# A hybrid attention layer: branch A on 704 key slots, a stacked half tile, V weights split ahead of ZB

## The chip, the cores and the metric

The kernel is one program on the 8 cores of a Trainium2 chip. Each core computes 128 of the 1024 tokens and shares nothing with the others. The metric is the device time of the slowest core in microseconds (us), the median of the runs. The engines are PE (TensorE), DVE (VectorE), ACT (ScalarE), POOL (GpSimd) and SP, which here only issues DMAs.

## The reference, cut to what matters

```python
u = rmsnorm(h, norm_in_gain); proj = u @ w_in          # (1024, 1024) @ (1024, 3524)
qa, ka, va, za, qb, ckv, zb, iq, ik, iw = split_columns(proj)
# branch A: a query sees keys at distances up to (128, step 1), (512, step 4), (2048, step 16)
o_a = dilated_mixture(rope(qa), rope(ka), va)           # 8 heads of 64
y_a = rmsnorm(o_a * silu(za))
# branch B: an indexer picks 256 keys per query, attended through a latent of 128
I[t, s] = sum_h iw[t, h] * relu(iq[t, h] . ik[s]);  sel = top_k(I, 256)
o_b = softmax(qb . kb[sel]) @ ckv[sel] @ w_uv           # 8 heads
y_b = rmsnorm(o_b * silu(zb))
out = rmsnorm(h + concat(y_a, y_b) @ w_out)
```

## The kernel before, in words

**Tokens.** A core owns 128 queries, every second position from 769 on. All 1024 tokens sit in slots: 0 to 511 are positions 512 to 1023 in their order, then come the odd and then the even positions below 512. Branch A uses six tiles of 128 slots (`TA`, `NKA` = 768); branch B uses all.

**Products in three parts.** Each float32 operand is split in a rounded high part (made on ACT: `uhi`, `whi`, `khi`) and the rest as a low part (`ulo` on DVE; `wlo` on POOL, for the chunk of K on DVE). A product is three matmuls, high by high, high by low, low by high (`three`, L841 to L843).

**First stage** (to 37.4 us). For each of 8 slices `k` of the contraction, x and `wfirst` are loaded, split on ACT, DVE and POOL and multiplied for all tokens; ACT squares x and DVE adds the squares up (`xacc`). The rotary angles (`angles`) stand on DVE ahead of it. Behind it PE sums the squares over partitions, DVE forms the means `ms`, POOL the factor `rs`, and everything that leaves PSUM waits for `rs`.

**Units.** The rest of `w_in` comes in chunks of 512 columns (448 for K): K, ZA, ZB, V, QA, QB in the order of `STREAM`. A unit is one chunk times one token tile (6 units for K, 6 for V) or times the own queries, 24 matmuls in 8 steps `k`, in the order of `UNITS`. PE waits, in the first unit of a chunk, for the low part of every slice. The high parts of a chunk are written by ACT into one of two buffers (`CHUNK_SET`), once PE has finished the chunk that was there (`CHUNK_BEFORE`). Each engine's program is written out by hand in one order, and an engine waits in place: on POOL the low parts (`lows`) alternate with the rotations of keys (`rope_key`); on ACT the high parts (`highs`) alternate with emptying PSUM (`evac`). A load may start when the low part six slots back is done.

**Index search.** Between K units PE transposes the index keys and multiplies them (`idx_scores`), ACT applies relu, DVE adds the score and then finds each query's 256th largest score bit by bit: 31 steps of about 2 us on DVE, with some work of other parts put between them (`DUTY_AT`).

**Attention.** `key_turn` transposes K, ACT and POOL split it, then per head of branch A: `scores` on PE, `mask` on DVE (with the table `strip`), `exps` on ACT, `p_turn` on PE, copies of the transposed weights on ACT and DVE (`p_copy`), `values` on PE. Branch B and the output projection follow.

Of the kernel before, what the change touches and what calls it, by code (L numbers as in the profile page):

```python
# [61 lines left out]
OWN = slice(QPOS0 - (SEQ - NEAR), NEAR, 2)  # L62
# [6 lines left out]
STREAM = [C_K, C_ZA, C_ZB, C_V, C_QA, C_QB, C_OUT0, C_OUT1]  # L69
CHUNK_SET = {C_FIRST: 1, C_K: 0, C_ZA: 1, C_ZB: 1, C_V: 1, C_QA: 0, C_QB: 0, C_OUT0: 1, C_OUT1: 0}  # L70
# [5 lines left out]
UNITS = [("F", 0), ("K", 0), ("K", 1), ("K", 2), ("ZA", 0), ("K", 3), ("K", 4), ("ZB", 0), ("K", 5),  # L76
         ("V", 0), ("V", 1), ("QA", 0), ("V", 2), ("V", 3), ("QB", 0), ("V", 4), ("V", 5)]
# [3 lines left out]
CHUNK_BEFORE = {C_ZA: C_FIRST, C_ZB: C_ZA, C_V: C_ZB, C_QA: C_K, C_QB: C_QA, C_OUT0: C_V}  # L81
# [58 lines left out]
DUTY_AT = {9: [("clo",)], 20: [("kbT", 0), ("kbT", 1)], 26: [("qa",)]}  # L140
# [3 lines left out]
def hybrid_layer(nc, xt, xrows, wfirst, wkeys, wrest, cols, pos, bits, strip_in, caus_in, g_kv_in, g_ik_in,  # L144
# [21 lines left out]
    with ctx:  # L166
# [250 lines left out]
        def _(pool):  # L417
            g = nc.gpsimd
            inv = np.float32(THETA) ** (-np.arange(0, ROT, 2, dtype=np.float32) / np.float32(ROT))
            for j in range(HALF):  # L420
# [1156 lines left out]
```

## Time and profile before

| what | value |
|---|---|
| median of 3 runs | 215.34 us (214.9 to 235.77) |
| the profiled execution | 214.87 us |
| its span, core 1, the longest of 8 | 213.1 us (the others 210.9 to 212.1) |
| PE busy | 195.1 us, 92% of the span |
| DVE, ACT, POOL busy | 165.8, 135.5, 117.6 us |
| PE's idle time before its first matmul | 7.9 us |
| PE's last product ends at about | 204.8 us |

The profile was taken on core 1. Of 3 runs one was disturbed (235.77). A row of a timeline gives start and duration in us, then engine, source line, operation, what it writes from what, the shapes and the count, and in brackets the idle time ahead of it and what ended that. The matmuls are pipelined: what one costs is the distance to the start of the next, shorter than its duration.

### The profile page before, as it was taken

What the parts mean: (1) busy time and instruction counts of PE and PEld (TensorE: products, weight loads), DVE (VectorE), ACT (ScalarE), POOL (GpSimd) and SP (SyncE); (2) the same over time, 40 slices, a digit from 0 to 9 for tenths busy, and PEclk for the clock granted to TensorE, in tenths of its full rate; (3) what the DMA queues carried; (4) which work ended last, traced back from release to release, by engine and by line L of the source; (5) the groups of instructions that cost most, each with busy time, mean ns of one, the idle gap of its engine ahead of it and who ended that gap; (6) DMA issues with size and microseconds to landing.
All of it is one profiled execution on the core that took longest, in us unless ns stands there. A gap on an engine that the chain in (4) does not pass through costs nothing. (4 is left out here: it accounts for less than half of the span.)

```text
span 213.1 us, 3365 instructions; the slowest of 8 cores (210.9 to 213.1 us)
## 1 busy us (share of the span) xinstructions
PE 195.1 (92%) x1122; PEld 169.7 (80%) x1122; DVE 165.8 (78%) x374; ACT 135.5 (64%) x280; POOL 117.6 (55%) x138
## 2 busy tenths in 40 slices
PE   0399999999899999989999999999999999899980
PEld 0399999999688989858877888888899898788750
DVE  4388999585289999999999998729998797835452
ACT  2579999177486675625555344858676989934232
POOL 2224431548927897999999957332661402862011
PEclk9999999999999999999999999999999999999998
DMA  4999895813840573694641650000652110620002
GB/s 75 272 300 299 255 290 178 223 63 66 185 146 0 116 197 87 191 246 144 209 122 42 181 175 0 5 0 0 137 181 80 49 49 3 124 73 3 2 0 98
DMA packets 13681, 25.91 MB, mean 122 GB/s; under 512 B 2272, under 2 KB 3424, under 8 KB 13664
## 3 DMA queue, kind: packets, MB, share of 16 engines
q1 hardware_dynamic: 13664, 25.70, 43.4%
q8 instruction: 9, 0.15, 0.3%
q14 instruction: 8, 0.07, 0.1%
HBM read 25.17 MB, written 0.52 MB: 121 GB/s over the span
## 5 line engine op out<-in xcount | busy, mean ns | idle before, releaser
L436 POOL TENSOR_TENSOR wlo<-wraw,whi 128x512 fp32r<-128x512 f32 x56 | 73.3, 1339 | 32.3 <-ACT whi L563 30.4
L841 PE MATMUL psum<-whi,uhi 128*128 128x512 f32 (+1 forms) x128 | 50.3, 393 | 0.8 <-POOL wlo L436 0.8
L842 PE MATMUL psum<-wlo,uhi 128*128 128x512 f32 (+1 forms) x128 | 49.0, 383 | 0.0
L843 PE MATMUL psum<-whi,ulo 128*128 128x512 f32 (+1 forms) x128 | 49.0, 382 | 0.0
L563 ACT ACTIVATE whi<-wraw 128x512 fp32r<-128x512 f32 (+1 forms) x62 | 36.2, 623 | 12.1 <-DMA wraw<-wrest 11.7
L1314 DVE TENSOR_SCALAR_CACHE_REDUCE hits<-score,cand 128x1024 uint8<-128x1024 f32 x31 | 39.4, 1270 | 0.0
L841 PEld LDWEIGHTS psum<-whi,uhi 128*128 128x128 f32 x128 | 24.3, 189 | 6.0 <-POOL wlo L436 2.4
L843 PEld LDWEIGHTS psum<-whi,ulo 128*128 128x128 f32 x128 | 24.2, 189 | 4.0
L842 PEld LDWEIGHTS psum<-wlo,uhi 128*128 128x128 f32 x128 | 24.3, 190 | 3.5
L478 POOL TENSOR_TENSOR flo<-fraw,fhi 128x516 fp32r<-128x516 f32 x8 | 10.8, 1350 | 19.8 <-ACT fhi L600 19.8
L1156 DVE TENSOR_TENSOR plo<-psum,phi 128x512 fp32r<-128x512 f32 x16 | 10.6, 687 | 7.1 <-ACT phi L573 4.2
L841 PE MATMUL psum<-fhi,uhi 128*128 128x256 f32 (+1 forms) x50 | 14.2, 284 | 0.1
L843 PE MATMUL psum<-fhi,ulo 128*128 128x256 f32 (+1 forms) x50 | 14.0, 281 | 0.0
L842 PE MATMUL psum<-flo,uhi 128*128 128x256 f32 (+1 forms) x50 | 14.0, 280 | 0.0
L573 ACT ACTIVATE phi<-psum 128x512 fp32r<-128x512 f32 x16 | 9.5, 601 | 6.8 <-PE psum L836 6.7
L1379 DVE CUSTOM_DVE_ANT_0 sm_a<-psum,strip 128x768 f32<-128x768 f32 x8 | 7.6, 958 | 6.1 <-PE psum L843 5.9
L1031 PE MATMUL psum<-va,pt 128*128 128x128 f32 x96 | 12.0, 275 | 0.0
L1031 PEld LDWEIGHTS psum<-va,pt 128*128 128x128 f32 x96 | 11.4, 192 | 0.1
L1379 DVE CUSTOM_DVE_ANT_0 sm<-psum,score 128x1024 f32<-128x1024 f32 x8 | 9.6, 1221 | 2.2 <-PE psum L1011 2.1
L535 POOL TENSOR_TENSOR klo<-kraw,khi 128x512 fp32r<-128x512 f32 (+1 forms) x8 | 8.0, 1016 | 5.7 <-ACT kraw L578 5.6
L723 ACT ACTIVATE sm<-sm,shift 128x1024 f32<-128x1024 f32 x8 | 9.2, 1151 | 2.7 <-DVE shift L1379 2.7
L836 PEld LDWEIGHTS psum<-ident,sm 128*128 128x128 f32 x64 | 8.7, 172 | 1.8 <-issue 0.5
(234 smaller groups left out, 459.4 us busy)
## 6 DMA issues: line engine op xcount, KB each, us to landing
wraw<-wrest SPq DMA_DIRECT2D x56, 256.0 KB, 3.6
xraw<-xt SPq DMA_DIRECT2D x7, 512.0 KB, 7.3
fraw<-wfirst SPq DMA_DIRECT2D x8, 258.0 KB, 6.0
wraw<-wkeys SPq DMA_DIRECT2D x6, 224.0 KB, 6.2
xraw<-xt SPq DMA_DIRECT2D x2, 256.0 KB, 5.4
caus<-caus SPq DMA_DIRECT2D x1, 512.0 KB, 6.0
h<-xrows SPq DMA_DIRECT2D x1, 512.0 KB, 6.3
fgain<-fgain SPq DMA_DIRECT2D x1, 512.0 KB, 6.2
```

What stands on the lines that cost most here:

```text
L436: g.tensor_tensor(split_of(c, 1)[:, k, 0:CHUNK_W[c]], raw, hi, ALU.subtract).then_inc(s_wlo, 1)
L478: g.tensor_tensor(flo[:, k, :], fraw[:, k % NX, :], fhi[:, k, :].bitcast(F32), ALU.subtract)\
L563: a.activation(split_of(c, 0)[:, k, 0:CHUNK_W[c]], raw, ACT.Copy).then_inc(s_whi, 1)
L573: ins = a.activation(dst, src, ACT.Copy, **({"scale": scales[n]} if scales else {}))
L723: a.activation(v, v, ACT.Exp, bias=shift[:, i:i + 1], scale=-1.0, accum_out=denom[:, i:i + 1]).then_inc(s_ex, 1)
L841: te.matmul(dst, xh, wh, start=first, stop=False, **kw)
L842: te.matmul(dst, xh, wl, start=False, stop=False, **kw)
L843: return te.matmul(dst, xl, wh, start=False, stop=last, **kw)
L1031: ins = te.matmul(values_a(head), pt[:, head % 2, j * P:(j + 1) * P], va[:, j, head * HD:head * HD + P], start=(j == 0), stop=(j == TA - 1))
L1156: ins = v.tensor_tensor(dst, src, hi.bitcast(F32), ALU.subtract)
L1314: return v.tensor_scalar(hits[:, :], score[:, :], threshold, None, ALU.is_ge, ALU.add, accum_out=cnt[:, 0:1])
L1379: v.tensor_tensor_reduce(out=dst, in0=score_banks(i)[:, 0:n], in1=(strip if i < HA else score)[:, :], scale=-SCALE, scalar=3e38, op0=ALU.a ...
```

## The change

Slots 0 to 511 now hold, inside the core, the even positions first and then the odd ones (`even_first`, `in_halves`). Of the even ones the first 64 (positions 512 to 638) lie further than 128 from every query and at an odd distance, so branch A never needs them. Their place in `uhi` takes the low part of the other 64 tokens of that tile. Tile 0 so holds low parts over high parts of 64 tokens, and its K and V units are 16 matmuls (high and low weights) in place of 24. For K, a product with `fold` (two identities side by side, added) sums both halves as it transposes; for V, the transposed weights of those 64 slots are copied onto both halves of the partitions. Branch A then has 704 slots (`NA`), scored as two matmul groups of 352 columns.

Around it: the stream is K, ZA, V, QA, ZB, QB; ZB uses buffer 0, the same as QA and QB; units, rotations and duties have a new order; the zeroing of `qahi` and `qalo` goes from POOL to ACT; `angles` goes behind the first stage and covers ten columns; the load of positions goes behind the fourth pair of x loads, with four small ones more; `strip` is reordered by three copies on DVE (a new duty).

```diff
-STREAM = [C_K, C_ZA, C_ZB, C_V, C_QA, C_QB, C_OUT0, C_OUT1]
-CHUNK_SET = {C_FIRST: 1, C_K: 0, C_ZA: 1, C_ZB: 1, C_V: 1, C_QA: 0, C_QB: 0, C_OUT0: 1, C_OUT1: 0}
+STREAM = [C_K, C_ZA, C_V, C_QA, C_ZB, C_QB, C_OUT0, C_OUT1]
+CHUNK_SET = {C_FIRST: 1, C_K: 0, C_ZA: 1, C_ZB: 0, C_V: 1, C_QA: 0, C_QB: 0, C_OUT0: 1, C_OUT1: 0}
-UNITS = [("F", 0), ("K", 0), ("K", 1), ("K", 2), ("ZA", 0), ("K", 3), ("K", 4), ("ZB", 0), ("K", 5),
-         ("V", 0), ("V", 1), ("QA", 0), ("V", 2), ("V", 3), ("QB", 0), ("V", 4), ("V", 5)]
+UNITS = [("F", 0), ("K", 1), ("K", 2), ("K", 3), ("ZA", 0), ("K", 4), ("K", 0), ("K", 5),
+         ("V", 1), ("V", 0), ("QA", 0), ("V", 2), ("ZB", 0), ("V", 3), ("QB", 0), ("V", 4), ("V", 5)]
-CHUNK_BEFORE = {C_ZA: C_FIRST, C_ZB: C_ZA, C_V: C_ZB, C_QA: C_K, C_QB: C_QA, C_OUT0: C_V}
+CHUNK_BEFORE = {C_ZA: C_FIRST, C_V: C_ZA, C_QA: C_K, C_ZB: C_QA, C_QB: C_ZB, C_OUT0: C_V}
-DUTY_AT = {9: [("clo",)], 20: [("kbT", 0), ("kbT", 1)], 26: [("qa",)]}
+DUTY_AT = {9: [("clo",)], 16: [("kbT", 0), ("kbT", 1)], 19: [("strip",)], 24: [("qa",)]}
...
-            sp.dma_start(posr[:, :], pos).then_inc(s_pos, 16)
             for k in range(KT):
...
+                if k == NX - 1:
+                    sp.dma_start(posr[:, :], pos).then_inc(s_pos, 16)
+                    for e in range(2):
+                        for half in (V_HALF, K_HALF):
+                            sp.dma_start(posn[half, e, :], pos[e:P:2, :]).then_inc(s_pos, 16)
...
             lows(C_ZA)
-            rope_key(0)
             pool.wait_ge(s_csq, T)
...
+            lows(C_V, 0, 4)
             rope_key(1)
-            lows(C_ZB)
             rope_key(2)
-            rope_key(3)
-
-            lows(C_V)
+            lows(C_V, 4)
+            lows(C_QA)
...
-            lows(C_QA)
-            rope_key(4)
-            rope_key(5)
-
-            pool.wait_ge(s_tr, USE_AT[("kbT", 1)] + 1)
-            for q in (qahi, qalo):
-                g.memset(q[:, :, :, :].bitcast(F32), 0.0).then_inc(s_pad, 1)
+            for t in KEY_ORDER[2:-1]:
+                rope_key(t)
...
+            lows(C_ZB)
             rope_query("QA", 1)
             lows(C_QB)
+            rope_key(KEY_ORDER[-1])
             rope_query("QB", 2)
...
             highs(C_ZA, 0, 1)
-            evac("K", 0)
+            a.activation(uhi[:, :, 0:HALFT], ulo[:, :, HALFT:P].bitcast(F32), ACT.Copy).then_inc(s_stacked, 1)
+            evac("K", 1)
...
+                if t == 0 and kind in ("K", "V"):
+                    c = UNIT_CHUNK[kind]
+                    hi, lo, w = split_of(c, 0), split_of(c, 1), CHUNK_W[c]
+                    pe.wait_ge(s_stacked, 1)
+                    pe.wait_ge(s_pev, n - 2)
+                    for k in range(KT):
+                        te.matmul(psum[:, unit_bank(n), 0:w], uhi[:, k, 0:P], hi[:, k, 0:w], start=k == 0, stop=False)
+                        ins = te.matmul(psum[:, unit_bank(n), 0:w], uhi[:, k, 0:P], lo[:, k, 0:w], start=False,
+                                        stop=k == KT - 1)
+                    ins.then_inc(s_proj, 1)
+                    return
...
+                te.matmul(tbank(name)[:, P:P + HALFT], ka[:, 0, cols], fold[:, :], start=True, stop=True)                    .then_inc(s_tr, 1)
...
-                    for cols in (slice(0, 512), slice(512, NKA)):
-                        ins = three(dst[:, cols], qahi[:, p, e, :], qalo[:, p, e, :], khi[:, p, cols], klo[:, p, cols],
-                                    True, True)
+                    for n in range(2):
+                        cols = slice(n * (NA // 2), (n + 1) * (NA // 2))
+                        ins = three(dst[:, n * 512:n * 512 + NA // 2], qahi[:, p, e, :], qalo[:, p, e, :],
+                                    khi[:, p, cols], klo[:, p, cols], True, True)
...
-                v.scalar_tensor_tensor(ulo[:, k, 0:512], x[:, 0:512], gain, uhi[:, k, 0:512].bitcast(F32),
+                v.scalar_tensor_tensor(in_halves(ulo[:, k, 0:NEAR]), even_first(x[:, 0:NEAR]), gain,
+                                       in_halves(uhi[:, k, 0:NEAR]).bitcast(F32),
...
-            angles()
             dve.wait_ge(s_cols, 16)
             for k in range(KT):
                 first_split(k)
                 add_square(k)
+            angles()
             for k in range(KT // 2):
                 k_low(k)
...
-                v.tensor_copy(pt[:, head % 2, 512:NKA], tbank(name)[:, 0:NKA - 512]).then_inc(s_fv, 1)
+                b = tbank(name)
+                v.tensor_copy(pt[:, head % 2, 512:5 * P], b[:, 0:P])
+                for lanes in (V_HALF, K_HALF):
+                    ins = v.tensor_copy(pt[lanes, head % 2, 5 * P:NKA], b[V_HALF, P:2 * P])
+                ins.then_inc(s_fv, 1)
```

On DVE, at the end of the first stage, the order was (`xacc` are the squares added up, `wlo` here the low part of K's weights, `ms` the means):

```order
L1224 TENSOR_TENSOR xacc<-psum,xacc 128x512 x2
L1230 TENSOR_TENSOR wlo_95<-wraw,whi_93 128x448 x4
L1245 TENSOR_SCALAR ms<-psum 128x8
L1246 TENSOR_SCALAR ms<-psum 128x1
L1230 TENSOR_TENSOR wlo_95<-wraw,whi_93 128x448 x2
```

and it is now:

```order
L1280 TENSOR_TENSOR xacc<-psum,xacc 128x512 x2
L1235 CAST post<-posr 128x9
L1237 CAST post<-posn 64x4 x2
L1238 CAST post<-posn 128x1
L1239 TENSOR_TENSOR ang<-post,freq 128x80
...
L1255 TENSOR_SCALAR ang_153<-ang_153 128x80
L1286 TENSOR_TENSOR wlo_97<-wraw,whi_95 128x448 x4
L1301 TENSOR_SCALAR ms<-psum 128x8
L1302 TENSOR_SCALAR ms<-psum 128x1
L1305 TENSOR_SCALAR ms<-psum 64x1 x2
```

Fifteen small instructions of the angles now stand between the last squares and the low parts of K, and so ahead of the means.

On POOL, from the third chunk of low parts to the fifth, the order was (`wlo` low parts of a chunk: of V, then QA, then QB; `kb` the keys of branch B, `ka` of branch A, a rotation is four instructions of which the first stands here):

```order
L436 TENSOR_TENSOR wlo_96<-wraw,whi_94 128x512 x8
L451 TENSOR_TENSOR ropeA<-kb,cosd 128x256
...
L436 TENSOR_TENSOR wlo_95<-wraw,whi_93 128x512 x8
L451 TENSOR_TENSOR ropeA<-ka,cosd 128x128
...
L451 TENSOR_TENSOR ropeA<-ka,cosd 128x128
...
L522 MEMSET qahi 128x1024
L522 MEMSET qalo 128x1024
L451 TENSOR_TENSOR ropeA<-qraw,cosd 128x128
...
L436 TENSOR_TENSOR wlo_95<-wraw,whi_93 128x512 x8
```

and it is now (QA, then ZB, then QB):

```order
L465 TENSOR_TENSOR wlo_97<-wraw,whi_95 128x512 x8
L480 TENSOR_TENSOR ropeA<-kb,cosd 128x256
...
L480 TENSOR_TENSOR ropeA<-ka,cosd 128x128
...
L480 TENSOR_TENSOR ropeA<-ka,cosd 128x128
...
L480 TENSOR_TENSOR ropeA<-ka,cosd 128x128
...
L465 TENSOR_TENSOR wlo_97<-wraw,whi_95 128x512 x8
L480 TENSOR_TENSOR ropeA<-qraw,cosd 128x128
...
L465 TENSOR_TENSOR wlo_97<-wraw,whi_95 128x512 x8
L480 TENSOR_TENSOR ropeA<-ka,cosd 128x128
```

Three key rotations and that of `kb` now stand between the low parts of QA and those of ZB, one key rotation goes behind QB, and all three chunks are in one buffer.

## Rows read from the trace of the kernel before

**Rows 1.** The page, part 1: busy time, share and instructions of each engine.

```profile
PE 195.1 (92%) x1122; PEld 169.7 (80%) x1122; DVE 165.8 (78%) x374; ACT 135.5 (64%) x280; POOL 117.6 (55%) x138
```

**Rows 2.** Stretches of core 1: us, busy PE, PEld, DVE, ACT, POOL, PEclk, DMA, GB/s.

```profile
65.80:88.60 22.80, 22.80 (x121) 20.80 (x120) 21.70 (x54) 15.24 (x31) 20.71 (x25) 1.00 0.45 113
88.60:95.40 6.80, 6.23 (x25) 4.27 (x24) 6.41 (x19) 2.55 (x5) 6.80 (x7) 1.00 0.97 265
95.40:125.40 30.00, 29.56 (x133) 23.77 (x132) 28.53 (x73) 14.20 (x25) 27.71 (x33) 1.00 0.50 150
143.10:171.70 28.60, 28.43 (x206) 25.77 (x204) 26.12 (x43) 22.04 (x41) 11.78 (x8) 1.00 0.30 86
```

**Rows 3.** Single units, PE alone: us, PE busy, PEclk, DMA, GB/s.

```profile
65.80:70.70 4.90, 4.90 (x26) 1.00 0.00 2
95.40:100.95 5.55, 5.55 (x26) 1.00 0.47 146
101.70:107.90 6.20, 5.97 (x27) 1.00 0.71 210
```

**Rows 4.** Timeline of PE: two matmuls of 256 columns, and the index product.

```profile
29.32 0.28 PE L842 MATMUL psum<-flo,uhi 128*128 128x256 f32 x1
29.43 0.28 PE L843 MATMUL psum<-fhi,ulo 128*128 128x256 f32 x1
...
58.16 0.50 PE L931 MATMUL psum<-ikhi,iqst 128*128 128x512 f32 x1 [0.88 <-DVE score L1307]
```

**Rows 5.** Timeline of DVE: first and last of 12 angle instructions, K's low parts, means.

```profile
2.94 0.17 DVE L1183 CAST post<-posr 128x9 f32<-128x9 int32 x1 [1.96 <-DMA posr<-pos]
...
5.64 0.20 DVE L1200 TENSOR_SCALAR ang<-ang 128x72 f32<-128x72 f32 x1
...
35.10 2.21 DVE L1230 TENSOR_TENSOR wlo<-wraw,whi 128x448 fp32r<-128x448 f32 x4
39.59 0.17 DVE L1245 TENSOR_SCALAR ms<-psum 128x8 f32<-128x8 f32 x1 [2.27 <-PE psum L896]
```

**Rows 6.** Timeline of SP: the load of positions, ahead of the first of x.

```profile
1.17 0.42 SPq L358 DMA_DIRECT2D posr<-pos  x1
```

**Rows 7.** Timeline of POOL: the factor rs, low parts, rotations.

```profile
39.90 2.13 POOL L443 TENSOR_TENSOR rs<-ms,neg_half 128x9 f32<-128x9 f32 x1 [7.26 <-DVE ms L1246]
...
48.67 10.01 POOL L436 TENSOR_TENSOR wlo<-wraw,whi 128x512 fp32r<-128x512 f32 x8 [1.41 <-DVE ikdup L1291]
...
66.93 0.46 POOL L451 TENSOR_TENSOR ropeA<-ka,cosd 128x128 f32<-128x128 f32 x1
...
68.62 5.06 POOL L436 TENSOR_TENSOR wlo<-wraw,whi 128x512 fp32r<-128x512 f32 x4
...
94.48 0.75 POOL L451 TENSOR_TENSOR ropeA<-kb,cosd 128x256 f32<-128x256 f32 x1
...
97.02 10.05 POOL L436 TENSOR_TENSOR wlo<-wraw,whi 128x512 fp32r<-128x512 f32 x8
...
113.87 10.06 POOL L436 TENSOR_TENSOR wlo<-wraw,whi 128x512 fp32r<-128x512 f32 x8
```

**Rows 8.** Timeline of ACT: a late weight slice; from V2's end to QB's slices 4, 5.

```profile
56.10 0.63 ACT L563 ACTIVATE whi<-wraw 128x512 fp32r<-128x512 f32 x1 [2.75 <-DMA wraw<-wrest]
...
113.61 0.69 ACT L633 ACTIVATE va<-psum,rs 128x512 f32<-128x512 f32 x1 [2.72 <-PE psum L843]
...
115.77 1.15 ACT L563 ACTIVATE whi<-wraw 128x512 fp32r<-128x512 f32 x2
```

**Rows 9.** Groups of DVE by form: busy us, mean ns of one, idle ahead.

```profile
L1379 DVE CUSTOM_DVE_ANT_0 sm_a<-psum,strip 128x768 f32<-128x768 f32 x8 | 7.6, 958 | 6.1 <-PE psum L843 5.9
...
L1212 DVE SCALAR_TENSOR_TENSOR tlo<-xraw,gains,thi 128x256 fp32r<-128x256 f32 x8 | 3.8, 475 | 0.0
...
L1388 DVE COPY pt<-psum 128x256 f32<-128x256 f32 x8 | 3.4, 420 | 0.0
...
L1167 DVE SCALAR_TENSOR_TENSOR iklo<-psum,ikcol,ikhi 128x256 fp32r<-128x256 f32 x2 | 0.9, 476 | 0.0
```

More of the change, by code:

```diff
@@ L61 @@
 NKA = TA * P
-OWN = slice(QPOS0 - (SEQ - NEAR), NEAR, 2)
+HALFT = P // 2
+NA = NKA - HALFT
+OWN = slice(NEAR - P, NEAR)
+OWN_SLOTS = slice(QPOS0 - (SEQ - NEAR), NEAR, 2)
 FIRSTW = HD + LAT + HD + IH * HD + IH
@@ L137, in rounded, with even_first, in_halves @@
     return sum(e == "V" and m[0] != "P" for m, e in USES[:USE_AT[name] + 1])
-DUTY_AT = {9: [("clo",)], 20: [("kbT", 0), ("kbT", 1)], 26: [("qa",)]}
+def even_first(v):
+    return v.rearrange("p (j two) -> p two j", two=2)
+def in_halves(v):
+    return v.rearrange("p (a c) -> p a c", a=2)
+V_HALF, K_HALF = slice(0, HALFT), slice(HALFT, P)
+KEY_ORDER = [t for kind, t in UNITS if kind == "K"]
+DUTY_AT = {9: [("clo",)], 16: [("kbT", 0), ("kbT", 1)], 19: [("strip",)], 24: [("qa",)]}
 TIE_STEPS = 7
@@ L694, in _ @@
                 part_high(("kbT", n), *natural(kbhi, ("kbT", n), n))
-            evac("QA", 0)
+            highs(C_ZB, 2, 6)
+            for q in (qahi, qalo):
+                a.activation(q[:, :, :, :].rearrange("p n e q -> p (n e) q"),
+                             ident[:, :].unsqueeze(1).to_broadcast([P, HA, P]), ACT.Copy, scale=0.0).then_inc(s_pad, 1)
+            evac("V", 2)
+            highs(C_ZB, 6)
+            evac("ZB", 0)
             highs(C_QB, 0, 4)
-            evac("V", 2)
+            evac("V", 3)
             def q_high(lanes, e):
@@ L710, in key_high @@
                     act.wait_ge(s_proj, UNIT_AT["QB", 0] + 1)
-                for n, cols in enumerate((slice(0, 512), slice(512, NKA))):
+                    act.wait_ge(s_sorted, 3)
+                for n, cols in enumerate((slice(0, 512), slice(512, NA))):
                     name = ("K", p, n)
@@ L935, in key_turn @@
                 pe.wait_ge(s_rk, TA)
-                pairs = [ka[:, t, p * P:(p + 1) * P] for t in range(TA)]
-                turn(("K", p, 0), pairs[0:4])
-                turn(("K", p, 1), pairs[4:TA])
+                cols = slice(p * P, (p + 1) * P)
+                turn(("K", p, 0), [ka[:, t, cols] for t in range(1, TA - 1)])
+                name = ("K", p, 1)
+                bank_free(name)
+                te.matmul(tbank(name)[:, 0:P], ka[:, TA - 1, cols], ident[:, :], start=True, stop=True,
+                          is_transpose=True)
+                te.matmul(tbank(name)[:, P:P + HALFT], ka[:, 0, cols], fold[:, :], start=True, stop=True)                    .then_inc(s_tr, 1)
             def doubled(v):
@@ L950, in idx_query @@
                 turn(("iq",), [own_i[:, j * HD:(j + 1) * HD] for j in range(IH)])
-            unit("K", 0)
-            unit("K", 1, {6: idx_query})
-            unit("K", 2, {1: idx_keys, 5: lambda: [idx_scores(n) for n in range(4)]})
+            unit("K", 1)
+            unit("K", 2, {6: idx_query})
+            unit("K", 3, {1: idx_keys, 5: lambda: [idx_scores(n) for n in range(4)]})
             for n in range(4, 6):
@@ L957, in _ @@
             unit("ZA", 0, {2: lambda: [idx_scores(n) for n in range(6, 2 * IH)]})
-            unit("K", 3)
             unit("K", 4)
+            unit("K", 0)
+            unit("K", 5)
             pe.wait_ge(s_ckvn, T)
@@ L1016, in p_turn @@
                 v = sm_a[head % SM_A // 2][:, head % 2, :]
-                tiles = [v[:, j * P:(j + 1) * P] for j in range(TA)]
+                tiles = [v[:, j * P:min((j + 1) * P, NA)] for j in range(TA)]
                 turn(("P", head, 0), tiles[0:4])
@@ L1162, in ik_low @@
                 if n == 0:
[L1163 removed]
+                    parts = [(even_first(iklo[:, NEAR:SEQ]), in_halves(b), even_first(ikhi[:, NEAR:SEQ]))]
                 else:
[L1165 to L1167 removed]
+                    parts = [(iklo[:, cols], src, ikhi[:, cols]) for cols, src in
+                             ((slice(1, NEAR, 2), b[:, 0:256]), (slice(0, NEAR, 2), b[:, 256:512]))]
+                for dst, src, hi in parts:
+                    ins = v.scalar_tensor_tensor(dst, src, g, hi.bitcast(F32),
                                                  ALU.mult, ALU.subtract)
@@ L1321, in duty @@
                         .then_inc(s_clo, 1)
+                elif name[0] == "strip":
+                    dve.wait_ge(s_strip, 32)
+                    for first, slots in ((0, slice(2 * P, NEAR, 2)), (P, slice(1, NEAR, 2)), (5 * P, slice(P, 2 * P, 2))):
+                        n = (slots.stop - slots.start + 1) // 2
+                        v.tensor_copy(strip[:, first:first + n], stripn[:, slots]).then_inc(s_sorted, 1)
                 elif name[0] == "kbT":
```

145 lines of the change are left out of this document (79 added, 66 removed).

## The prediction

> **What bounds the kernel now.** I read the page first: PE is busy 92% of the span [rows 1]. A share alone says little, so I cut the span in stretches [rows 2]. Between 65.8 and 88.6 us PE is busy in all of 22.80 us, and so it is nearly everywhere from the first stage to 204.8 us. What leaves PE's program can leave the time, if PE doesn't wait instead. The same rows show who is next: POOL is busy 20.71 of 22.80, all 6.80 and 27.71 of 30.00 us. From 65.8 to 124 us POOL has nearly no slack either, and one stretch shows both: V0, the first unit of a chunk, took 6.80 us from 88.6 to 95.4, where V1 took 5.55 [rows 2, 3]. PE waited 1.25 us in it for low parts. QA0 took 6.20, so 0.65 of waiting [rows 3], and V2 with the wait behind it about 0.35: 2.25 us of waits in all. The question is whether POOL delivers earlier when PE has less to do.
>
> I take prices from distances of starts: a unit of 24 matmuls is 5.55 us at 512 columns (0.231 each), 4.87 at 448 (0.203) [rows 3]; one of 256 columns is 0.115 [rows 4]. On POOL a slice of low parts is 1.26 (four in 5.06), a key rotation 1.69 (66.93 to 68.62), that of kb 2.54 (94.48 to 97.02) [rows 7].
>
> **The change part by part, against the profiled execution (214.87 us; span 213.1, 1.8 around it; the median shown, 215.34, is 0.5 more).**
>
> *Matmuls that go.* K0 loses 8 of 448 columns: 8 x 0.203 = 1.6 us. V0 loses 8 of 512: 1.85. Scores of branch A: per head 3 x (0.231 + 0.115) = 1.04 become 6 of 352 columns, which lie between 0.115 and 0.231 and by the straight line at 0.159, so 0.95; 8 heads give 0.7. Transposes of keys: 4 times, a product in float32 (two passes) for one transpose and one more go, between nothing and 0.2 each; I take 0.11, +0.45. The sum of squares has one product more, 0.2, beside the angles.
>
> *The head.* Before, DVE computed the angles while x was still on its way (12 instructions from 2.94 to 5.84 [rows 5]). They cost nothing there. Now 15 stand behind the last squares at 35.10: 2.9 + 3 x 0.2 = 3.5 us, then the four low parts of K (2.2), then the means. DVE sat idle 2.27 us ahead of the means for PE's sums [rows 5], and that idle time takes up only part. The load of positions no longer stands ahead of x, worth its slot on the queue, 1.17 to 1.64 = 0.45 [rows 6]; the five small loads fall in a gap of the queue. So the means come at 35.10 - 0.45 + 3.5 + 2.2 = 40.35 and with four small instructions (0.3) end at 40.7, where rs began at 39.90 [rows 7]; rs has ten columns for nine, +0.2. Everything that waits for rs is 1.05 us late. PE itself isn't, for K1 needs the first low part at 38.8 and starts at about 39.1. What is late next: the index keys, and behind them POOL's low parts of ZA, which started on them at 48.67 [rows 7]; with them the last slice of ZA, which ACT got at 56.10 after 2.75 us of waiting, its slot being freed by POOL [rows 8]; behind it on ACT stands relu, behind relu the scores on DVE, and PE waited 0.88 us for those at 58.16 [rows 4]. There it is paid: **+1.05** (0.6 to 1.6, if the loads or rs differ). The search on DVE shifts as much and takes the strip copies, 0.75; it still ends a microsecond before PE has the first scores.
>
> *From ZA to QB.* Let T be ZA's end, 65.8 before; QB ended at T + 59.6. I follow both engines. POOL starts V at T + 1.35 (the high part has to be there), four slices, two rotations (K1's, which was done in idle time before, now stands here), four slices: T + 14.9. QA's high parts wait until K5 has left their buffer: start at 15.7, four slices to 20.8. The other four stand on ACT behind the copies of kb, and those behind PE's V1 and kb products (21.2): POOL goes on at 22.8, to 27.85. Then kb 2.5, three key rotations 5.05: 35.4. ZB's eight slices: 45.5. PE meanwhile, with 3.45 fewer us of matmuls and without the old waits, is done with V2 at T + 36.7 (before at 47.9: less ZB 5.55, less 3.45, less 2.25). It runs through ZB at POOL's pace and ends at 45.5 + 0.85 = 46.35, where unhindered it would end at 42.3: **a wait of 4 us inside ZB**. V3 ends at 51.9. QB's high parts need ZB's buffer free and evacuated; POOL does four slices by 51.9 and waits for the other four, for on ACT these stand behind the emptying of V3 and the rounding of qa. Before, that took from V2's end (113.5) to 116.3 with 0.3 of waiting in it [rows 8], so 2.5 us: T + 54.4, four slices 59.5, QB ends at 60.35. Cover that holds ACT's two zeroings of q (about 1 us each): ZB's own wait for POOL. Sum: 60.35 - 59.6 = **+0.75**; the 5.7 us freed are waited away. Bounds: POOL with none of its waits for ACT would end QB at 55.2, -4.4; PE unhindered at 54.0, -5.6; a slice at 1.38, as once at 88.6, +2.
>
> *Attention.* Scores -0.7, key transposes +0.45. On DVE a mask of 704 for 768 saves 0.07 of 0.96, but the copy of 256 columns (0.42, next start 0.34 later) [rows 9] becomes three of 128 columns. Between one column (0.15) and 256 each costs about 0.2 to the next start: +0.3 per head. DVE is busy 26.12 of 28.60 us there [rows 2] and late in heads 3 to 5 by the rank steps; at 153 PE already waits 0.3 for such a copy. Three copies and four shorter masks later it is 0.6 more, and PE comes 0.35 earlier: **+0.95** (0 to 1.5), afterwards DVE has idle time. The Trainium skill (Perfetto Trace Analysis, Optimizing Scalar/DVE Operations) says a DVE instruction on PSUM costs about 125 ns of access beside its columns. By that two more instructions a head would be 0.25, and the sum 0.2 lower.
>
> Sum: +1.05 + 0.75 - 0.7 + 0.45 + 0.95 = **+2.5**: 217.4 us against 214.87, 1.2% slower. Since it is to stand against the median of other runs I forecast **217.4**. Two versions of this kernel nearer than 2% can't be told apart by these verdicts; I call that no change.
>
> **Rivals.**
>
> *R1, the waits don't come back.* ACT's order costs POOL nothing (shorter emptying, PE later than I think), and POOL alone sets the pace: -4.4 in place of +0.75, so 212.2; with PE wholly unhindered 211.0. For it: PE is saved 3.45 us for sure and POOL 1.9 of zeroing. Against: POOL's work ahead of ZB is counted row by row, and all three chunks in one buffer can't be split ahead. 0.22 in all, of which 0.05 at 211.0.
>
> *R2, the first stage slows.* x is read with a step of two elements by ACT and DVE. DVE is dense there, 2.98 us a slice beside PE's 3.2. Were a strided element twice the price, DVE would lose 0.55 a slice (256 elements more are 0.28, [rows 9] and the 512 form at 0.75), of which 0.2 is hidden: 8 x 0.35 = 2.8, so 220.2, slower by over 2%. It decides from 0.2 us a slice on. Against it: the strided iklo took 476 ns where the packed tlo took 475 [rows 9]. 0.08.
>
> *R3, PE's clock.* Waiting for POOL in each step of ZB and QB, PE is busy only 60% of those 15 us. If the clock fell for it from 2.4 to 1.2 GHz, V3's 24 matmuls would take 0.23 us more each, 5.5 us in all, while QB's would mostly hide in its waits: about 222.5. The granted clock stayed 1.00 through the five waits between 88.6 and 95.4 [rows 2]. The Trainium skill (TensorE: Matmul & The Clock Gate, Part 1) has only two levels and a fall after idleness, which would make this one possible. The rows bear it out little: 0.04.
>
> *R4, DVE becomes the bound in branch A.* If small copies across partitions cost as much as the whole one (0.34 each, +0.7 a head), 8 heads give up to 4 us: 220.5. 0.06.
>
> **How the numbers follow.** The forecast (215.5 to 219.3) has 0.60. R1 reaches down to 212 and R2 and R4 up to 220.5. The range 212.2 to 220.2 leaves out the ends of R1, R2, R4 and R3, under 2 in 10. Faster by over 2% is below 211.0: 0.04. Slower by over 2% is above 219.6: R2, R3, R4 in part and the forecast's tail, 0.14. No change: 0.82.
>
> **What the profile would show.** Right: rs starts at about 40.8; PE waits 2 us for the score on DVE near 58 to 59; ZA ends near 66.9; QB ends near 127; the rows of POOL's low parts have as their wait ACT's high parts ahead of QA's fifth and QB's fifth slice; PE's waits for low parts rise from 0.8 us in its list to 4 or more, in ZB above all, and V0 takes 3.7. Wrong: QB ends ahead of 124 (R1), the first stage ends after 38 (R2), a clock below 1.00 behind 110 us (R3), or PE waits over 2 us for pt (R4).

## The result, and the profile after

The changed kernel took **218.12 us** (median of four runs, 216.88 to 219.66) against 215.12 for the kernel before in the same comparison: ratio **1.0135, 95% interval 1.0087 to 1.0183**. That is slower, by less than the 2% that the prediction called a change. The forecast was 217.4 in a range of 212.2 to 220.2. The profiled execution took 219.04 us; its span is 217.2 on core 3, the slowest, while the median of its eight cores is 214.8 (before: 213.1 on the slowest, 211.9 on the median). Ratios are made of executions in which both dies run at about the full granted clock; one kernel below ran at a mean of 0.85 to 0.87 on all eight cores each time, and its time is not used.

Stretches of core 3 from the end of ZA on (us, busy PE, PEld, DVE, ACT, POOL, PEclk, DMA, GB/s): K4 to V2, ZB, V3, QB with the turn ahead of it, then to the first scores of branch A, then branch A.

```profile
68.50:105.30 36.80, 36.80 (x186) 31.99 (x185) 34.98 (x88) 24.11 (x47) 32.35 (x43) 1.00 0.44 133
105.30:114.50 9.20, 7.41 (x25) 3.94 (x24) 8.88 (x21) 2.31 (x4) 9.20 (x9) 1.00 0.67 191
114.50:120.10 5.60, 5.60 (x25) 4.46 (x24) 5.28 (x14) 2.77 (x5) 4.66 (x7) 1.00 0.40 113
120.10:128.70 8.60, 7.08 (x30) 4.65 (x29) 8.23 (x19) 3.95 (x7) 6.87 (x7) 1.00 0.59 178
128.70:136.50 7.80, 7.80 (x47) 6.59 (x45) 7.37 (x21) 4.24 (x10) 4.99 (x9) 1.00 0.12 40
136.50:175.70 39.20, 38.13 (x262) 34.69 (x261) 33.33 (x73) 28.78 (x56) 17.12 (x14) 1.00 0.20 62
```

The first stretch is 36.8 us in which PE never waits; before, V0 and QA each held a wait [rows 2, 3]. ZB takes 9.2 us where a unit of 24 matmuls takes 5.55 [rows 3]: 3.6 of waiting, with POOL busy in every microsecond. QB takes 8.6 with the turn ahead of it, 2.6 of it waiting, and here POOL has idle time too (6.87 of 8.60). The list of waits of that core says for whom (waiter, waited for, us in all, times, longest):

```profile
PEld psum L873 <- POOL wlo L465: 8.1, 11, 1.1
...
PE psum L873 <- POOL wlo L465: 3.2, 10, 0.7
```

PE's own 3.2 us are less than the 3.6 + 2.6 that the distances of starts give, since PE counts as busy until a matmul's modelled end; the weight load, which runs ahead, shows more (8.1). POOL from the key rotations ahead of ZB to the end of QB's low parts, from its timeline (start, us, engine, line, form, count, idle ahead and who ended it):

```profile
98.57 0.47 POOL L480 TENSOR_TENSOR ropeA<-ka,cosd 128x128 f32<-128x128 f32 x1
...
100.26 0.47 POOL L480 TENSOR_TENSOR ropeA<-ka,cosd 128x128 f32<-128x128 f32 x1
...
101.96 0.46 POOL L480 TENSOR_TENSOR ropeA<-ka,cosd 128x128 f32<-128x128 f32 x1
...
103.66 10.01 POOL L465 TENSOR_TENSOR wlo<-wraw,whi 128x512 fp32r<-128x512 f32 x8
113.64 0.50 POOL L480 TENSOR_TENSOR ropeA<-qraw,cosd 128x128 f32<-128x128 f32 x1
...
116.09 5.04 POOL L465 TENSOR_TENSOR wlo<-wraw,whi 128x512 fp32r<-128x512 f32 x4 [0.86 <-ACT whi L587]
122.82 5.01 POOL L465 TENSOR_TENSOR wlo<-wraw,whi 128x512 fp32r<-128x512 f32 x4 [1.69 <-ACT whi L587]
```

Three rotations stand ahead of ZB's eight slices, which start 35.2 us behind ZA's end. In QB POOL waits twice for ACT's high parts.

The head, on the same core: DVE no longer waits for PE's sums ahead of the means (2.27 us before [rows 5]), and rs starts at 41.04 (39.90 before [rows 7]).

```profile
38.35 2.22 DVE L1286 TENSOR_TENSOR wlo<-wraw,whi 128x448 fp32r<-128x448 f32 x4
40.49 0.16 DVE L1301 TENSOR_SCALAR ms<-psum 128x8 f32<-128x8 f32 x1
...
41.04 2.41 POOL L472 TENSOR_TENSOR rs<-ms,neg_half 128x10 f32<-128x10 f32 x1 [8.61 <-DVE ms L1305]
```

PE itself is late too. From the first product of the sum of squares to K1's first it takes 2.44 us, where it took 1.94 to the first product of its first K unit before; the prediction had counted 0.2 more and let it vanish beside the angles. Core 0 before, and core 0 of the changed kernel:

```profile
36.89 1.95 PE L894 MATMUL psum<-ones,xacc 128*128 128x128 f32 x16
...
38.83 0.45 PE L841 MATMUL psum<-whi,uhi 128*128 128x448 f32 x1
```

```profile
36.40 1.99 PE L927 MATMUL psum<-ones,xacc 128*128 128x128 f32 x16
...
38.84 0.45 PE L873 MATMUL psum<-whi,uhi 128*128 128x448 f32 x1
```

PE paid the rest at the fifth score product, and then something came that the prediction had put elsewhere. PE's timeline on core 3 (0.88 of waiting stood there before [rows 4]):

```profile
59.14 0.50 PE L977 MATMUL psum<-ikhi,iqst 128*128 128x512 f32 x1 [1.55 <-DVE score L1365]
...
61.01 0.63 PE L875 MATMUL psum<-whi,ulo 128*128 128x512 f32 x1
61.44 0.63 PE L873 MATMUL psum<-whi,uhi 128*128 128x512 f32 x1
```

and the same place as stretches, where PEclk stands behind POOL's count:

```profile
61.00:64.00 3.00, 3.00 (x9) 2.34 (x7) 1.48 (x3) 1.25 (x4) 0.00 (x0) 0.50 0.42 128
64.00:68.40 4.40, 4.40 (x20) 3.57 (x19) 3.80 (x10) 3.33 (x18) 0.82 (x2) 0.99 0.00 0
```

A granted clock of 0.50 is the lower of the two levels, 1.2 GHz: seven products stand 0.43 us apart in place of 0.23. That is about 1.4 us on this core; the other 1.1 us by which its ZA ends later than the median core's come with its longer wait. Of the other seven cores six show no such products, and core 6 shows the lower level in the first stage alone, behind a gap of 2.24 us between two starts:

```profile
14.00:16.00 2.00, 1.75 (x8) 1.75 (x9) 2.00 (x5) 2.00 (x5) 0.30 (x2) 0.54 1.00 336
```

Its sum of squares starts 1.2 us behind the median core's, but its ZA ends with theirs. As a run is as long as its slowest core, it shows in the time: of the four runs, the two in which some core has a mean clock of 0.985 or less took 219.04 and 219.66, the two without took 217.20 and 216.88.

**Where the time went**, by medians over the eight cores of each profile: ZA ends 1.55 us later (64.43 to 65.98); from there to QB's end 0.5 more (59.6 to 60.2); from QB's end to the first scores 0.4 more; the heads of branch A 0.4 more (38.84 to 39.26); the rest the same. Sum 2.85, from 211.9 to 214.8.

### The profile page after: what moved, and what is told of

The parts are those of the page before. It is cut to its first block, busy times and chain, and to the rows that moved or that the text cites. A ratio compares the mean times of both kernels' runs of the same rounds, so it can differ in the third digit from the quotient of the medians.

```text
span 217.2 us, 3381 instructions; the slowest of 8 cores (213.0 to 217.2 us)
## 1 busy us (share of the span) xinstructions
PE 195.4 (90%) x1112; PEld 167.9 (77%) x1112; DVE 171.0 (79%) x398; ACT 137.4 (63%) x285; POOL 115.4 (53%) x137
## 4 chain that ended last, share of the span: by engine, by line
PE 34%; POOL 7%; DVE 5%; issue 3%; ACT 2%; POOLq 0%
POOL wlo L465 7%; PE psum L868 7%; PE psum L873 6%; PE psum L874 6%; PE psum L875 6%; PE psum L1081 4%; PE psum L1061 2%; PE psum L1060 2%; DVE zb L1520 1%; DVE rank L1423 1%; PE psum L1147 1%; DVE pt L1457 1%; DVE plo L1207 1%; ACT qahi L597 1%; ACT hg L842 0%
## 5 line engine op out<-in xcount | busy, mean ns | idle before, releaser
L873 PE MATMUL psum<-whi,uhi 128*128 128x512 f32 (+1 forms) x112 | 45.2, 404 | 3.3 <-POOL wlo L465 3.2
L874 PE MATMUL psum<-wlo,uhi 128*128 128x512 f32 (+1 forms) x112 | 43.4, 388 | 0.0
L875 PE MATMUL psum<-whi,ulo 128*128 128x512 f32 (+1 forms) x112 | 43.4, 387 | 0.0
L587 ACT ACTIVATE whi<-wraw 128x512 fp32r<-128x512 f32 (+1 forms) x62 | 35.4, 621 | 6.3 <-DMA wraw<-wrest 6.3
L873 PEld LDWEIGHTS psum<-whi,uhi 128*128 128x128 f32 x112 | 21.2, 189 | 11.3 <-POOL wlo L465 8.1
L875 PEld LDWEIGHTS psum<-whi,ulo 128*128 128x128 f32 x112 | 21.3, 190 | 3.9
L874 PEld LDWEIGHTS psum<-wlo,uhi 128*128 128x128 f32 x112 | 21.2, 190 | 3.0
L1262 DVE SCALAR_TENSOR_TENSOR ulo<-xraw,gains,uhi 128x512 fp32r<-128x512 f32 x8 | 9.0, 1124 | 5.8 <-ACT uhi L622 5.8
L868 PEld LDWEIGHTS psum<-ident,sm 128*128 128x128 f32 x64 | 9.6, 203 | 1.5 <-issue 0.5
L1445 DVE CUSTOM_DVE_ANT_0 sm_a<-psum,strip 128x704 f32<-128x704 f32 x8 | 7.0, 890 | 4.5 <-PE psum L875 4.3
```

The lines of the kernel that those rows point to most:

```text
L587: a.activation(split_of(c, 0)[:, k, 0:CHUNK_W[c]], raw, ACT.Copy).then_inc(s_whi, 1)
L868: ins = te.matmul(b[0:v.shape[1], j * P:(j + 1) * P], v, ident[:, :], start=True, stop=True, is_transpose=True)
L873: te.matmul(dst, xh, wh, start=first, stop=False, **kw)
L874: te.matmul(dst, xh, wl, start=False, stop=False, **kw)
L875: return te.matmul(dst, xl, wh, start=False, stop=last, **kw)
```

## Experiments

The theory, in three parts: (A) the head is late because DVE has 3.5 us more work where it had 2.3 idle; (B) the matmuls saved come back as waits for POOL in ZB and QB; (C) the three small copies cost PE about 1 us. The rival to B is the prediction's own first rival turned round: that the waits are no bound of POOL's work but follow from two written orders, of POOL and of ACT.

### POOL's order: `e2_rotations_behind_zb`

```diff
-            for t in KEY_ORDER[2:-1]:
-                rope_key(t)
+            rope_key(3)
...
             lows(C_ZB)
+            rope_key(4)
             rope_query("QA", 1)
-            lows(C_QB)
+            lows(C_QB, 0, 4)
+            rope_key(0)
+            lows(C_QB, 4)
```

> The changed kernel, with POOL's key rotations 4 and 0 no longer ahead of ZB's low parts but behind them and in the middle of QB's. Theory (the 3.6 us that PE waits in ZB come from POOL's fixed order, three rotations of 1.69 ahead of ZB's eight low parts): ZB's low parts start 3.4 us earlier, as soon as ACT has their high parts; PE's wait in ZB shrinks from 3.6 to about 0.3; QB's second half is then bound by ACT's high parts behind the emptying of V3, so QB ends 2 to 3.4 earlier and the time falls by 2 to 3 us. Rival (as the prediction has it, POOL's total work up to QB is the bound and a reorder only moves the wait from ZB to QB): QB's end moves by under 0.7 and the time by as much. Second rival: the end of QB moves, but DVE's search, which ends at 135 to 137 us, then holds back the masks and the gain is under 1 us.

Measured: ratio to the kernel before 1.0025 (0.9983 to 1.0067), so about 1.1% below the changed kernel, if the two ratios are divided. POOL on core 1, where ZA ends at 64.4:

```profile
96.31 10.07 POOL L465 TENSOR_TENSOR wlo<-wraw,whi 128x512 fp32r<-128x512 f32 x8 [0.26 <-ACT whi L589]
...
109.83 5.06 POOL L465 TENSOR_TENSOR wlo<-wraw,whi 128x512 fp32r<-128x512 f32 x4
```

ZB's low parts start 31.9 us behind ZA's end; in the changed kernel it was 35.2. QB ends 2.2 earlier behind ZA's end (58.0), and the first scores come 2.2 earlier (65.8 for 68.0). On core 1 PE's wait in ZB falls from 3.6 to 0.5, while the one in QB grows from 2.6 to 3.6: 1 us of the wait moved, the rest came back. The rival that only moves the wait (under 0.7) is out. In this profile, cores 5 and 7 fall to 1.2 GHz in QB, the place that the prediction's third rival named. It costs them 0.5 to 0.7 us at QB's end, about half of what the slow products take; the rest hides in QB's waits. Core 7:

```profile
120.00:124.00 4.00, 3.74 (x10) 2.62 (x10) 3.86 (x8) 0.00 (x0) 3.92 (x6) 0.57 0.69 177
```

### ACT's order: `e3_qb_highs_early`

```diff
-            highs(C_QB, 0, 4)
+            highs(C_QB, 0, 6)
             evac("V", 3)
...
-            highs(C_QB, 4)
+            highs(C_QB, 6)
```

> The changed kernel; on ACT the fifth and sixth high part of QB stand ahead of the emptying of V3 and the rounding of qa, not behind them. Theory (PE's wait of 2.6 us in QB comes from ACT's order): POOL starts QB's fifth slice 1.6 us earlier, QB ends 1.6 to 2.5 earlier, and the time falls by about as much. Rival (POOL's total work is the bound): POOL waits 0.86 + 1.65 us for ACT in QB, so no more than 1.6 can come back, and less if the slots of raw weights are then late.

Measured: ratio 1.0043 (1.0017 to 1.007). POOL does QB's eight slices in one piece; its second wait of 1.6 us for ACT is gone:

```profile
112.75 10.07 POOL L465 TENSOR_TENSOR wlo<-wraw,whi 128x512 fp32r<-128x512 f32 x8 [0.86 <-ACT whi L587]
```

QB ends 58.5 behind ZA's end, 1.65 earlier: the wait for ACT that POOL had, to a tenth. The prediction's step that ACT's order sets QB's second half is shown.

### Both orders: `e9_pool_and_act_order`

```diff
-            for t in KEY_ORDER[2:-1]:
-                rope_key(t)
+            rope_key(3)
...
             lows(C_QB)
-            rope_key(KEY_ORDER[-1])
+            for t in KEY_ORDER[3:]:
+                rope_key(t)
...
-            highs(C_QB, 0, 4)
+            highs(C_QB, 0, 6)
...
-            highs(C_QB, 4)
+            highs(C_QB, 6)
...
-            unit("V", 4, {2: lambda: key_turn(0), 6: lambda: key_turn(1)})
+            unit("V", 4, {6: lambda: key_turn(0)})
+            key_turn(1)
```

> The changed kernel with both orders changed: POOL does ZB's low parts behind one key rotation, then the query's, QB's eight slices and only then the other three key rotations; ACT has two more high parts of QB ahead of V3's emptying; PE's first key transposes stand at V4's slice 6 in place of 2. Theory (both waits, 3.6 in ZB and 2.6 in QB, are waits for an order and not for POOL's total work): QB ends 4.5 to 5 us earlier than 60.2 behind ZA's end, and the first scores 2.2 to 4 us earlier than 67.9 behind it (they then wait for POOL's rotations and K's low parts); the time falls by 2.2 to 3, as DVE's search, 3.2 us ahead of its third mask, allows. Rival (POOL's work is the bound): the first scores come no earlier than with the rotations moved alone, 65.8 behind ZA's end.

Measured: **213.51 us against 215.06, ratio 0.9933 (0.9904 to 0.9962)**: it beats the kernel before, by 0.7%, under the 2% line but clear of its interval, and the changed one by about 2% (0.9933 over 1.0135). Core 0, where ZA ends at 66.5; ZB, V3, QB, and from QB's end to the first scores:

```profile
103.20:109.30 6.10, 5.82 (x25) 4.35 (x24) 5.81 (x16) 2.18 (x4) 6.10 (x7) 1.00 0.68 210
109.30:114.90 5.60, 5.60 (x25) 4.46 (x24) 5.35 (x16) 3.81 (x7) 4.71 (x7) 1.00 0.37 116
114.90:121.80 6.90, 6.48 (x29) 4.79 (x28) 6.53 (x18) 2.91 (x5) 6.89 (x7) 1.00 0.68 206
121.80:130.70 8.90, 7.91 (x46) 6.58 (x44) 8.47 (x21) 4.12 (x10) 7.60 (x17) 1.00 0.14 48
```

ZB takes 6.1 for 9.2 and QB 6.9 with its turn for 8.6. QB ends 55.3 behind ZA's end, 4.9 earlier, near the 55.2 that the prediction had put as a bound for POOL with none of its waits for ACT. That they meet is chance: here two rotations (3.4) went behind QB and one wait for ACT (1.6) is gone, while POOL's others stay. The first scores come 3.75 earlier (64.2): 1.1 us stay behind as a new wait, since two key transposes now stand close together and the second needs a bank that ACT empties. The row names it:

```profile
PE psum L868 <- ACT kraw L602: 1.0, 1, 1.0
```

DVE's search did not become the bound; its third mask still waited for PE:

```profile
140.38 0.89 DVE L1446 CUSTOM_DVE_ANT_0 sm_a<-psum,strip 128x704 f32<-128x704 f32 x1 [2.44 <-PE psum L875]
```

### The old order of chunks: `e6_old_order`

```diff
-STREAM = [C_K, C_ZA, C_V, C_QA, C_ZB, C_QB, C_OUT0, C_OUT1]
+STREAM = [C_K, C_ZA, C_ZB, C_V, C_QA, C_QB, C_OUT0, C_OUT1]
...
-         ("V", 1), ("V", 0), ("QA", 0), ("V", 2), ("ZB", 0), ("V", 3), ("QB", 0), ("V", 4), ("V", 5)]
+         ("V", 1), ("V", 0), ("QA", 0), ("V", 2), ("V", 3), ("QB", 0), ("V", 4), ("V", 5)]
```

(ZB stands between K0 and K5; POOL's and ACT's lists and three steps of DVE's search duties follow it.)

> The changed kernel, with the old order of chunks: ZB ahead of V, in the second weight buffer, so that V, QA and QB follow as in the kernel before; the stacked half tile, 704 slots and the late angles stay. Theory (the 5.7 us that PE no longer works or waits ahead of V2 come back as waits because POOL is the bound from ZA's end to QB, whatever the order): the end of QB lies within 1 us of the changed kernel's (60.2 after ZA's end), with the waits in V1 (4 us or more, since its three products a slice take 0.7 and POOL delivers one in 1.25) and before QB in place of ZB, and the time is the same within 0.5%. Rival (the reorder is what loses the gain, as three chunks through one buffer make ZB and QB wait for it in turn): QB ends 2 us or more earlier and the kernel is faster than both.

Measured: ratio 1.0191 (1.0161 to 1.0222). By medians the first scores come 67.8 behind ZA's end, for 68.0: the same, as expected. What stands between is not what was expected. PE waits about 2 us in V1 where 4 or more were expected, about 2.4 in QA, and not at all for low parts in QB (core 2). QB ends 1.5 earlier, more than the 1 that the theory allowed, and PE then waits 1.1 us for qalo, which DVE writes at a later search step here. All three runs compared had one core at a mean clock of 0.984 or 0.985; in the profile it is core 5, at 1.2 GHz in ZA, behind a gap of 2.41 us between two starts of matmuls:

```profile
60.30:62.70 2.40, 2.40 (x7) 1.83 (x6) 1.86 (x4) 1.72 (x5) 0.00 (x0) 0.50 0.63 209
```

So moving the chunks changes the first scores by 0.2 us, that new wait included. Since POOL's duties moved with the chunks, this run can't say which piece of the old order is worth what.

### The small copies: `e4_half_tile_doubled_by_pe`

```diff
-                turn(("P", head, 1), tiles[4:TA])
...
+                te.matmul(b[:, 0:P], tiles[4], ident[:, :], start=True, stop=True, is_transpose=True)
+                te.matmul(b[V_HALF, P:2 * P], tiles[5], ident[:, :], start=True, stop=True, is_transpose=True)
+                te.matmul(b[K_HALF, P:2 * P], tiles[5], ident[:, :], start=True, stop=True).then_inc(s_tr, 1)
...
-                v.tensor_copy(pt[:, head % 2, 512:5 * P], b[:, 0:P])
-                for lanes in (V_HALF, K_HALF):
-                    ins = v.tensor_copy(pt[lanes, head % 2, 5 * P:NKA], b[V_HALF, P:2 * P])
-                ins.then_inc(s_fv, 1)
+                v.tensor_copy(pt[:, head % 2, 512:NKA], b[:, 0:2 * P]).then_inc(s_fv, 1)
```

> The changed kernel, with the transposed half tile doubled by PE (one ordinary product with the identity into the upper 64 partitions, about 0.14 us a head) so that DVE copies 256 columns once instead of three copies. Theory (the three copies cost PE about 0.95 us in all by making it wait for pt): DVE's copy falls from 0.75 to 0.42 per head, PE's wait for pt (1.0 us in the changed kernel) goes, PE gets 1.1 us of products: between 0.5 faster and 0.5 slower, so no change in the time. Rival (the copies hold back masks and through them exps and scores beyond the named wait): 1 us or more faster.

Measured: 220.31 us in a single execution, without a ratio, beside 214.4 to 215.8 of the kernel before. PE's wait for pt (1.0 us in the changed kernel, longest 0.8) is gone from the list, but branch A's heads take 42.3 us for 39.3. The extra product was mis-sized. PE's timeline of one head:

```profile
147.25 0.43 PE L1073 MATMUL psum<-ident,sm_a 128*64 128x128 f32 x2
147.62 1.60 PE L1085 MATMUL psum<-va,pt 128*128 128x128 f32 x12
```

From the first row's start to the next is 0.37 us, and the six transposes of a head, 0.66 in the changed kernel (147.40 to 148.06 on core 1), become 1.12: 0.46 a head in place of 0.14, with the values' products 0.1 longer. Eight heads make 4.4, less the 1.0 of waits: 3.4, of which 3.0 show. So the named wait of 1.0 goes, and at most 0.4 came back beside it; the rival's further gain does not show. As PE is 0.55 slower per head here, which gives DVE that much slack, the run does not rule out a hidden cost.

### The head: `e1_angles_ahead` and `e8_means_earlier`

```diff
-                if k == NX - 1:
-                    sp.dma_start(posr[:, :], pos).then_inc(s_pos, 16)
...
+            a.dma_start(posr[:, :], pos).then_inc(s_pos, 16)
+            for e in range(2):
+                for half in (V_HALF, K_HALF):
+                    a.dma_start(posn[half, e, :], pos[e:P:2, :]).then_inc(s_pos, 16)
...
+            angles()
             dve.wait_ge(s_cols, 16)
```

> The changed kernel, with the angles' 15 instructions on DVE again ahead of the first stage and the five small loads of positions on ACT's queue, ahead of its first instruction. Theory (the head is 1.05 us late because the angles stand between the last squares and the means, and PE pays for it as its wait ahead of the fifth score product): rs starts 1.0 to 1.4 us earlier than in the changed kernel (median of its cores 41.2), the longest wait ahead of the fifth score product falls from 1.6 to about 0.6 us, ZA ends 1.0 earlier on the median core, the low parts of V, QA and ZB start as much earlier, and the time falls by 1.0; by up to 1.6 more on a core whose clock no longer falls after that wait. Rival 1 (the delay of rs is hidden, or another engine's turn sets the wait): rs earlier, ZA's end the same, time the same. Rival 2 (five loads on ACT's queue delay its first copies): the first stage starts later and eats the gain.

Neither the theory's gain nor quite the rival's loss. DVE, on core 1:

```profile
9.73 0.17 DVE L1234 CAST post<-posr 128x9 f32<-128x9 int32 x1 [8.77 <-DMA posn<-pos]
```

The last of the five small loads landed at 9.7 us, behind x and the first weights; until past 13 DVE did angles while PE waited 3.1 for the first low part of x. The first stage ended 6 us late, its second half at a granted clock of 0.88. Why the clock stayed low in every execution of this kernel (235.13 to 236.06 us) is open. The run says nothing on the head's term; it shows that with loads this late the angles hold the first stage up.

```diff
+            k_low(0)
             angles()
-            for k in range(KT // 2):
-                k_low(k)
...
-            for k in range(KT // 2, KT):
+            for k in range(1, KT):
```

> The changed kernel; on DVE only the first low part of K stands ahead of the angles, the other three behind the means (the first try at the angles put them ahead of the first stage, where their loads came too late and held it up; here nothing ahead of the last squares changes). Theory (the means are late because angles and four low parts stand ahead of them): rs starts 1.2 to 1.6 us earlier than in the changed kernel (median of its cores 41.2), the fifth score product's wait falls below 0.6 on every core, ZA ends about 1.0 earlier, no core shows 1.2 GHz in ZA, and the time falls by 1 us (2.5 where a core would have lost its clock). Rival (the wait is set by ACT's or POOL's own work behind rs, or K's low parts now hold up PE's K1): ZA's end moves by under 0.3 and so does the time.

Measured: 218.44 us, ratio 1.0207 (1.0166 to 1.0249): no gain. On core 0:

```profile
40.08 0.17 DVE L1300 TENSOR_SCALAR ms<-psum 128x8 f32<-128x8 f32 x1 [1.41 <-PE psum L931]
...
40.59 2.78 DVE L1286 TENSOR_TENSOR wlo<-wraw,whi 128x448 fp32r<-128x448 f32 x5
...
51.45 3.79 POOL L465 TENSOR_TENSOR wlo<-wraw,whi 128x512 fp32r<-128x512 f32 x3 [1.41 <-DVE ikdup L1348]
```

The means wait for PE's sums again, and rs starts 1.2 us earlier on the median core (39.97 for 41.2). But ZA's low parts start 10.8 behind rs where it was 9.06, because DVE has the other low parts between the means and the index keys. PE also waits for the second of them in K1 (0.99 us between two starts that else stand 0.20 apart). ZA ends 29.5 behind the start of the sums for 28.8. The theory that the means' place alone sets the head falls. Two readings stay, and the run does not separate them: DVE's whole work between its last squares and the index keys, and the 0.8 us that PE itself loses in K1. Giving K's first low parts to POOL, idle for 8.6 us in the changed kernel there, would test the first and was not run.

### All of it: `e7_all_orders`

The edits of the fastest version and of the last run together.

> The changed kernel with the orders of the last run and K's last three low parts behind the means. Theory (head and ZB/QB waits are independent terms that add): the time is that of the run with POOL's and ACT's orders less 1 us, 1% or more below the kernel before; what is late next is DVE's search, so the third mask no longer waits for PE. Rival (DVE's search is the bound once QB is early, and it starts at the scores of the index, so only the head's term counts for it): the gain is the head's alone beyond the first 3 us.

Measured: 214.49 us, ratio 1.0013 (0.9981 to 1.0045), 1 us slower than without the head's edit. From ZA's end to the first scores it is 64.25, as there; ZA's end behind the sums 29.5, as in the run before. The terms do add, but one has the wrong sign. Four of twelve runs have a core at 0.986 or less and take 215.4 to 216.5; the others 214.1 to 214.9.

## Why the prediction came out as it did

- **Head, +1.05: late DVE work held as a cause, the size was low.** rs came 1.1 to 1.4 late and was paid at the score product, as said (the prediction's own terms for rs add up to 0.95, not 1.05); the end of ZA moved 1.55 on the median core. Core by core it varies: other kernels with the same head ended ZA at 65.0 to 65.8, 0.6 to 1.4 late, so part of the difference is spread between executions. "PE itself isn't" late was wrong by 0.5: the sum of squares takes that much longer. The wait for the score was 1.55 on core 3, where 2 was forecast, and 1.0 or less on the others. Where the prediction took the means to be the link, the run with earlier means spoke against them; that DVE's total work is the link is a reading, not shown.
- **ZA to QB, +0.75: measured 0.5.** V0 took 3.77 (3.7), V2 ended at T + 36.8 (36.7), QB at T + 60.2 (60.35). The following of both engines, slice by slice, held. (PE's own list shows 3.2 us of waits for low parts, not 4 or more; by the distances of starts they are 6.2 in ZB and QB.) The first rival, that the waits don't come back, lost for this change. But "all three chunks in one buffer can't be split ahead" was not why: POOL had slices it could have done in place of rotations, and two edits of order took back 4.9 of the 5.7 us.
- **Attention.** The straight line for 352 columns gave 0.159 and a matmul took 0.16. The key transposes and fold products cost 0.37 ahead of the first scores, with the last pair behind them. PE waited 1.0 for pt, where 0.95 was taken. DVE's copies cost more than put down: the three take 0.80 to the next instruction's start where one took 0.34, +0.46 a head, not +0.3. On core 3:

```profile
149.23 0.28 DVE L1455 COPY pt<-psum 128x128 f32<-128x128 f32 x1
149.43 0.57 DVE L1457 COPY pt<-psum 64x128 f32<-64x128 f32 x2
150.03 2.29 DVE L1423 TENSOR_TENSOR_SCAN rank<-eq 128x1024 f32<-128x1024 bf16 x1
```

  The Trainium skill (Perfetto Trace Analysis, Optimizing Scalar/DVE Operations) puts the access of a DVE instruction on PSUM at about 125 ns; by that the prediction's estimate was 0.25. Of this case's copies, 128 columns took 285 ns and 256 took 420, so the part without columns is 150, and the third copy's columns are the rest.
- **Strided reads (second rival, 220.2): no.** ACT's form of 512 columns went from 714 to 757 ns and DVE's from 1030 to 1124; the first stage is as long as before within 0.2 us.
- **The clock (third rival): the mechanism is there, the place was wrong.** Nothing fell behind 110 us in this profile, through waits of 3.6 and 2.6. It fell on core 3 in ZA, behind one gap of 1.9, and on core 6 in the first stage. The prediction costed a longer score wait only by its length. With the rotations moved it did fall in QB, on two cores, and there about half of it hid in QB's waits; this rival had said most. The Trainium skill (TensorE: Matmul & The Clock Gate, Part 1) gives the clock gate two levels and a fall after idleness; this trace agrees on the levels (0.50 and 1.00) and shows both falls behind a gap.
- The median of the runs is 0.7 above the forecast. The terms that were too small are the head's (0.5 on the median core) and attention's (0.4 + 0.4 against 0.7 for the sum), those too large ZA to QB's (0.2); the sum had nothing for the runs in which some core's clock falls, about 2 us longer. That the median is so near is in part luck: it lies between two runs without such a core (217.04 on average, 0.4 below the forecast) and two with one (219.35, 2.0 above).

## What to carry to other kernels

When a change frees PE in a stretch where another engine has no slack, follow that engine's written order first: here 4.9 us came back at QB's end (3.75 at the first scores), not from less work but from low parts moved ahead of rotations that nobody waited for yet, and from two copies moved ahead of one that had to wait for PE. Moving work off a busy spot helps only if it leaves the engine's path to the next hand-over: moved behind the means here, K's low parts stood ahead of the index keys. Before adding small loads and work ahead of a first stage, ask when the loads land.

## What the runs showed of the hardware

- PE's clock fell from 2.4 to 1.2 GHz on single cores after a gap between two starts of matmuls, in ZA or QB for five to seven products of 0.43 us, while others of the same execution stayed at full clock. A fall followed gaps of 1.92 and 2.24 us (changed kernel, cores 3 and 6), 2.41 (old order of chunks, core 5) and 2.09 (rotations moved, cores 5 and 7). None followed gaps of 2.06 to 2.15 on the other six cores of that same execution, 1.87 (doubled by PE, core 0) and 2.44 (both orders, core 3, whose rows below say 1.00 throughout). The gap's length alone doesn't decide it, and what does is open. Runs with a core at a mean of 0.986 or less took 1 to 2.5 us more than the others, with the changed kernel and in the last two runs; the slow products themselves are about 1.4 us of it in ZA, and a fall in QB cost 0.5 to 0.7 at QB's end.

```profile
57.00:60.00 3.00, 0.92 (x5) 0.53 (x4) 1.02 (x2) 2.27 (x5) 3.00 (x3) 1.00 0.82 268
60.00:64.00 4.00, 4.00 (x18) 3.03 (x18) 3.46 (x6) 3.65 (x9) 0.00 (x0) 1.00 0.73 149
```

- An ordinary float32 product of 128 columns with the identity, alone among transposes, costs 0.37 to the next start; one of 64 columns with `fold` 0.14 (128.35 to 128.49, core 1 of the changed kernel).
- Five loads of 2 to 4.5 KB, issued from 0.73 on ACT's queue while x streamed in on SP's, were all there only at 9.7 us.
